# Value tiles by seven products in the pairs next to the down products, in a kernel of two transformer blocks

## Chip, core and metric

The kernel runs on one core of a Trainium2 chip. The metric is the device time of one execution in microseconds (us); a verdict compares the medians of several executions of the kernel before and after on one chip.

## The reference

Two blocks on 512 tokens of width 1024, in float32. The change touches only three of the four feed-forward layers of the second block, of width D_FF = 2816:

```python
def swiglu(h, wg, wu, wd):
    return (jax.nn.silu(h @ wg) * (h @ wu)) @ wd

def second_block(x, ...):
    for i in range(DEPTH_2):
        x = x + 0.5 * swiglu(rmsnorm_2(x, ffn_norm1[i]), ffn1_wg[i], ffn1_wu[i], ffn1_wd[i])
        ...  # attention
        x = x + 0.5 * swiglu(rmsnorm_2(x, ffn_norm2[i]), ffn2_wg[i], ffn2_wu[i], ffn2_wd[i])
    return x
```

`h @ wg` is called the gate below, `h @ wu` the value, the product with `wd` the down product.

## The kernel before

**Precision.** Every float32 operand is split into a high part in the rounded format fp32r and a low part, the rest: ACT copies the high part, DVE (for some tiles POOL) subtracts it from the source. A product is then three matmuls: high by low, low by high, high by high. H is the normed x in eight chunks of 128 rows (`Hh`, `Hl`), P the gated product (`Ph`, `Pl`).

**One list of steps.** `order` writes the whole program as one list of steps; each engine's program walks the list and does what falls to it, in the list's order. An engine waits at the head of its queue, and what stands behind waits too. So the place of a step in the list sets the order on every engine that has a part in it.

**The stages.** The four feed-forward layers are s0 to s3; s1, s2 and s3 run in `ffn_seven`. A layer has three thirds of 8, 8 and 6 chunks of 128 of the width 2816 (`THIRDS`), each with 4, 4 or 3 pairs (h, j): h is the third, j the pair. A pair is a gate tile "a" and a value tile "b" of 1024x256 weights. After the pairs of a third come four down tiles "d" (i = 0 to 3), whose products are added to x.

**Two ways to do a tile.** Done densely, a tile is two banks of 8 depths x 3 matmuls of 128x512. Done with seven products (as in Strassen's scheme: the depth in two halves, the columns in two, the tokens in two), it is 7 x 4 x 3 = 84 matmuls of 128x256. The gate tiles are done so from pair (0, 3) on; pairs (0, 0) to (0, 2) are dense (`pair_eight`), and so are all value tiles. `pair_seven` does a pair with a gate tile of the one kind and a value tile of the other. Products 4 to 7 use sums of H's blocks, which lie in the upper half of P's buffers and are made once a stage ("hc" steps, whose sources pass through the buffer Z and M).

**A seven-product tile's weights** have four pieces: 0 (two blocks of the weights as they are), 1 (two sums), 2 (a block and a difference), 3 (one more sum, in the buffer WS, which has room for one tile). Products 1 and 2 read piece 0, products 5 and 6 piece 1, products 7 and 4 piece 2, product 3 piece 3. `feed(n, ...)` puts steps for tile n in the list: "sums" is three additions of 128x512 on POOL (L2915, L2917, L2918, the step w_sum), 4 is the fourth (L2925, w_sum4, which waits for piece 0's low part), and 0 to 3 fill a piece: ACT copies the high part (L1895, L1887 for a dense value tile's halves), DVE subtracts the low (L2303, L2297).

**Within a seven-product tile**, products 1, 6, 7 and 4 gather in one bank (fx), and ACT copies it out between them (the step cp, L1920): product 6 waits for the copy of product 1 (cp1), product 7 for that of 6 (cp2), product 4 for that of 7 (cp3). DVE adds the other banks to the copies (c11 L2319, c22 L2325, c12 L2331, c21 L2337); product 3 waits for c22. POOL scales them by the norm R (rm, L2938: m = 1 is 128x256, m = 0 is 128x512), ACT applies Silu (L1925). DVE scales the value bank (L2404) and multiplies the two (glu, L2548); the step "pair" copies the result to `Ph` (ACT, L1988) and subtracts the low part (DVE, L2279). The last value bank's glu and pair are put off to the next pair as a "tail", which stands behind cp1 and ahead of cp2 in the list.

**Loads** of the raw weights go from SP into two buffers; a load waits until the tile two before it is split. The half products live in `TMP`, three places that `Ring` hands out in turn.

The order of steps in `pair_seven`, of which the new functions are variants:

```python
feed(n + 2, "sums"); prod(n, 1); prod(n, 2); cp 1; tail(); c11
prod(n, 6); cp 2; split_half(n + 1, 0); prod(n, 5, 0, 2); prod(n, 7); cp 3; prod(n, 5, 2, 4); c22
split_half(n + 1, 1); feed(n + 2, 0, 4, 1)          # plain(n + 2) in the last pair
prod(n, 4); c21; prod(n, 3); c12; rm 0; rm 1; feed(n + 2, 2, 3)   # plain(n + 3)
dense b, first bank; silu 0; silu 1; finish 0; dense b, second bank; tail: finish 1
```

Of the kernel before, what the change touches and what calls it, by code (L numbers as in the profile page):

```python
# [23 lines left out]
COMBOS = (2, 3, 3, 2, 2)  # L24
PRODUCTS = {1: (0, 0, 0, "fx"), 2: (0, 1, 1, "fz"), 3: (3, 0, 2, "fy"), 4: (2, 1, 6, "fx"), 5: (1, 0, 3, "fy"),
            6: (1, 1, 5, "fx"), 7: (2, 0, 4, "fx")}
PIECE_DONE = {0: (1, 2), 1: (5, 6), 2: (7, 4), 3: (3,)}
GAINS = {"s1": ("ffn_norm2_2", 0), "s2": ("ffn_norm1_2", 8), "s3": ("ffn_norm2_2", 8)}

# [175 lines left out]

def is_seven(tile):
    name, key = tile[0:2]
    return name[:-1] in SEVEN and name[-1] == "a" and key >= (0, FIRST_SEVEN)


def places(tiles):

    col, held, holder, regions, side = [], [], [None] * 13, [0, 1, 2], 0
    for n, (name, key, _) in enumerate(tiles):
        tag, x = name[:-1], name[-1]
        if tag not in SEVEN:
            regions = regions[1:] + regions[:1]
            pieces = [(2048 * regions[2], 2048)]
        else:
            if x != "d" and key < (0, FIRST_SEVEN):  # L220
                mid, ends, other = regions = regions[1:] + regions[:1]
                pieces = [(2048 * other, 2048)]
            elif is_seven(tiles[n]):
                pieces = [(2048 * ends + 1024 * side, 1024), (2048 * mid, 1024), (2048 * mid + 1024, 1024)]
                side = 1 - side
            else:
                region = other if x == "b" else (ends, mid, other, ends)[key[1]]
                pieces = [(2048 * region, 2048)]
            if x == "d" and key[1] == 3:
                if key[0] < 2:  # L230
                    other, ends = ends, other
                else:
                    regions = [mid, other, ends]
        col.append([c for c, _ in pieces])
        slots = [range(c // 512, (c + w) // 512) for c, w in pieces]
        if is_seven(tiles[n]):
            slots.append(range(12, 13))
        held.append([[x for j, x in enumerate(holder[s] for s in rng) if x and x not in [holder[s] for s in rng][:j]]
                     for rng in slots])
        for piece, rng in enumerate(slots):  # L240
            for s in rng:
                holder[s] = (n, piece)
    return col, held


def order(tiles):
# [9 lines left out]
    def do(*step):  # L256
        steps.append(step)
# [216 lines left out]
    def ffn_seven(tag, nver=None, after=None, after_base=0):  # L474
# [20 lines left out]
        def tail():  # L495
            while tails:
                tails.pop(0)()
# [8 lines left out]
        def pair_seven(h, j, last_pair):  # L506
# [6 lines left out]
                tmps.take(t[c])  # L513
            do("cp", n, 1, t)
            tail()
            do("c11", n, t)
            prod(n, 6)
            do("cp", n, 2, t)
# [36 lines left out]
            do("used", nb)  # L555
            tails.append(lambda: finish(h, j, 1))

        def pair_eight(j):
            begins, leads = j == 0, j == FIRST_SEVEN - 1
            ba, bb = ([(tag + x, 0, j, c) for c in range(2)] for x in "ab")  # L560
# [23 lines left out]
            dense(bb[0:1], nb, 8, "H", scaled=True)  # L584
            finish(0, j, 0)
            if leads:
                feed(na + 2, 0, 4)
            combine(COMBOS[2 * j])
            dense(bb[1:2], nb, 8, "H", kw=1)
            do("used", nb)  # L590
            feed(na + 2, 2, 3)
            tails.append(lambda: finish(0, j, 1))
            if not leads:
                tail()
# [1 line left out]
        for h, (c0, n) in enumerate(THIRDS):  # L596
            last = (tag, h) == ("s3", 2)
            if last:
                todo[:] = [lambda i=i: x_turn(i // 4, i % 4) for i in range(8)]
            for j in range(n // 2):  # L600
                if h or j >= FIRST_SEVEN:
                    assert not combos
                    pair_seven(h, j, j == n // 2 - 1)
                else:
                    pair_eight(j)
            tail()
            if h == 2:
                h_new(tag + "_after")
                do("mark", ("mfree", tag))
# [22 lines left out]
    def x_turn(half, b):  # L632
        banks.take(("b_xt", half, b))
        do("x_turn", half, b, xv[4 * half:4 * half + 4])
# [570 lines left out]
def build(nc, a, out, ctx):  # L1205
# [64 lines left out]
    def f(ap):  # L1270
        return ap.bitcast(F32)
# [1 line left out]
    def bank(name):  # L1273
        return BANK[home[name]][:, :]

    def tmp(name):
        return TMP[:, home[name], 16:528]

    def vacated(name):

        if before[name] is None:
# [105 lines left out]

    def wflat(W, x, y):
        return W[:, :, :].rearrange("p a b -> p (a b)")[:, x:y]

    def weights(n, vi):
        o, k, w, _ = tiles[n][2][vi]
# [464 lines left out]
    def act_program(act):  # L1857
# [11 lines left out]
        for kind, *s in steps:  # L1869
# [44 lines left out]
            elif kind == "cp":  # L1914
                n, k, t = s
                m = int(k == 3)
                act.wait_ge(*at(("prod", n, {1: 1, 2: 6, 3: 7}[k])))
                v = tmp(t[m]) if k == 2 else vacant(t[m])
                z = 0 if k == 1 else 256
                run(v[:, z:z + 256], bank(("fx", n))[:, 0:256], ACT.Copy).then_inc(*act_out.up(("cp", n, k)))  # L1920
            elif kind == "silu_f":
# [140 lines left out]
            elif kind == "x_turn":  # L2062
                half, b, _ = s
                act.wait_ge(*at(("b_xt", half, b)))
                all_gone("b_done")
                if "s3" in SEVEN:
                    for r in (2, 3):
                        act.wait_ge(*at(("hc_lo", "s3", r)))
                run(x_rows(half, b), bank(("b_xt", half, b)), ACT.Copy).then_inc(
# [160 lines left out]
    def dve_program(dve):  # L2230
# [50 lines left out]
        for kind, *s in steps:  # L2281
# [27 lines left out]
            elif kind == "hc":  # L2309
                tag, r = s  # L2310
                q = slice(8 + 2 * r, 10 + 2 * r)
                dve.wait_ge(*at(("hc_hi", tag, r)))
                tt(Pl[:, q, :], hc_sums(r), f(Ph[:, q, :]), ALU.subtract).then_inc(*pair_lo.up(("hc_lo", tag, r)))  # L2313
            elif kind == "c11":
                n, t = s
                v = tmp(t[0])[:, 0:256]
# [881 lines left out]
```

## Time and profile before

| | us |
|---|---|
| median of three executions | 2646.99 (2646.88 to 2649.75) |
| the profiled execution | 2647.2 |
| its span, first to last instruction | 2645.9 |
| TensorE busy in it | 2616.8 |

The profile shows one execution. PE is TensorE, DVE VectorE, ACT ScalarE, POOL GpSimd, SP the engine that issues the loads. A row of the timeline gives start and duration in us, engine, line and operation, what it writes and reads with partitions x elements, and in brackets how long the engine was idle before and what ended that. Where a row stands for several instructions, it ends in their count. A group row gives the busy time in all and the mean of one in ns. TensorE's matmuls are pipelined, so the time of one, 0.28 or 0.39 us, is longer than the distance from one to the next.

### The profile page before, as it was taken

The page shows a single profiled execution, that of the slowest core. Times are in us where ns is not written, and L with a number is a line of the kernel's source. Part 1 is how long each engine was busy: PE and PEld are TensorE (multiplying, and loading weights), DVE is VectorE, ACT ScalarE, POOL GpSimd, SP SyncE. Part 2 cuts the span into 40 slices and gives each one's busy share as a digit, 9 for nine tenths or more (in the row PEclk, how much of TensorE's full clock was granted, in tenths as well). Part 3 has the DMA queues.
Part 4 walks back from the last instruction along what each step waited for, and adds up shares of the span by engine and source line. Part 5 has one row for each costly group of instructions (what it writes and reads, how often), then busy time and mean ns, then how long its engine had stood idle before and what let it go on. Part 6 is the DMA issues. An engine that isn't in the chain of part 4 may idle for free.

```text
span 2645.9 us, 33136 instructions
## 1 busy us (share of the span) xinstructions
PE 2616.8 (99%) x13424; PEld 2228.0 (84%) x13424; DVE 1556.7 (59%) x2398; ACT 1076.6 (41%) x1782; POOL 561.6 (21%) x556
## 2 busy tenths in 40 slices
PE   9999999999999999999999999999999989999999
PEld 8888888888887788779988888888988888888888
DVE  7637547565757445356777565564646677564653
ACT  4334334342454222236754233442423586443332
POOL 0000010000021000015541323121322587323230
PEclk9999999999999999999999999999999999999999
DMA  5332325523233444454422232323333101332322
GB/s 162 114 101 87 97 80 175 171 80 111 73 103 96 108 104 92 104 103 114 111 86 94 91 113 89 103 80 96 104 103 95 56 29 33 96 105 71 127 80 80
DMA packets 276400, 259.05 MB, mean 98 GB/s; under 512 B 40324, under 2 KB 266647, under 8 KB 276247
## 3 DMA queue, kind: packets, MB, share of 16 engines
q1 hardware_dynamic: 276231, 256.93, 32.4%
q8 instruction: 106, 1.74, 0.3%
q14 instruction: 47, 0.39, 0.0%
q10 hardware_dynamic: 16, 0.00, 0.0%
HBM read 242.23 MB, written 14.68 MB: 97 GB/s over the span
## 4 chain that ended last, share of the span: by engine, by line
PE 89%; DVE 4%; ACT 3%; issue 2%; POOL 2%; POOLq 0%; ACTq 0%; DVEq 0%
PE bank L1478 26%; PE bank L1480 26%; PE bank L1479 26%; PE bank L1578 3%; PE bank L1579 3%; PE bank L1580 3%; PE bank L1666 1%; DVE Wl L2290 1%; DVE Pl L2313 0%; PE bank L1730 0%; ACT Wh L1879 0%; POOL Wl L2903 0%; ACT Z L2214 0%; POOL TMP L2944 0%; DVE bank L2404 0%
## 5 line engine op out<-in xcount | busy, mean ns | idle before, releaser
L1478 PE MATMUL bank<-Hh,Wl 128*128 128x512 f32 x1752 | 688.6, 393 | 1.2 <-DVE Hl L2356 0.8
L1480 PE MATMUL bank<-Hh,Wh 128*128 128x512 f32 x1752 | 682.2, 389 | 0.0
L1479 PE MATMUL bank<-Hl,Wh 128*128 128x512 f32 x1752 | 682.1, 389 | 0.0
L2290 DVE TENSOR_TENSOR Wl<-RAW,Wh 128x1024 fp32r<-128x1024 f32 (+1 forms) x324 | 389.9, 1247 | 148.7 <-ACT Wh L1879 148.1
L1879 ACT ACTIVATE Wh<-RAW 128x1024 fp32r<-128x1024 f32 (+2 forms) x358 | 345.2, 1015 | 274.5 <-PE bank L1480 204.9
L1478 PE MATMUL bank<-Ph,Wl 128*128 128x512 f32 x1152 | 451.9, 392 | 0.8 <-DVE Wl L2290 0.4
L1480 PE MATMUL bank<-Ph,Wh 128*128 128x512 f32 x1152 | 448.6, 389 | 0.0
L1479 PE MATMUL bank<-Pl,Wh 128*128 128x512 f32 x1152 | 448.2, 389 | 0.0
L1478 PEld LDWEIGHTS bank<-Hh,Wl 128*128 128x128 f32 x1752 | 329.1, 188 | 71.7 <-issue 1.7
L1480 PEld LDWEIGHTS bank<-Hh,Wh 128*128 128x128 f32 x1752 | 328.9, 188 | 69.0
L1479 PEld LDWEIGHTS bank<-Hl,Wh 128*128 128x128 f32 x1752 | 329.1, 188 | 68.0 <-issue 1.7
L2944 POOL TENSOR_TENSOR TMP<-TMP 128x512 f32<-128x512 f32 x56 | 78.1, 1395 | 1188.4 <-ACT TMP L1952 1187.2
L2569 DVE SCALAR_TENSOR_TENSOR X<-bank,X 128x512 f32<-128x512 f32 x168 | 114.8, 688 | 247.4 <-PE bank L1480 246.8
L1478 PEld LDWEIGHTS bank<-Ph,Wl 128*128 128x128 f32 x1152 | 216.3, 188 | 47.3 <-DVE Wl L2290 0.9
L1480 PEld LDWEIGHTS bank<-Ph,Wh 128*128 128x128 f32 x1152 | 216.3, 188 | 45.3
L1479 PEld LDWEIGHTS bank<-Pl,Wh 128*128 128x128 f32 x1152 | 216.4, 188 | 44.7 <-issue 0.2
L2404 DVE TENSOR_TENSOR bank<-bank,M 128x512 f32<-128x512 f32 x172 | 116.8, 694 | 173.8 <-PE bank L1480 166.7
L1988 ACT ACTIVATE Ph<-TMP 128x512 fp32r<-128x512 f32 x110 | 69.4, 631 | 257.7 <-DVE TMP L2548 204.6
L2279 DVE TENSOR_TENSOR Pl<-TMP,Ph 128x512 fp32r<-128x512 f32 x126 | 96.8, 768 | 81.4 <-ACT Ph L1988 80.6
L1578 PE MATMUL bank<-Ph,Wl 128*128 128x256 f32 x384 | 110.4, 288 | 4.2 <-ACT TMP L1920 4.2
L1579 PE MATMUL bank<-Pl,Wh 128*128 128x256 f32 x384 | 108.4, 282 | 0.0
L1580 PE MATMUL bank<-Ph,Wh 128*128 128x256 f32 x384 | 108.3, 282 | 0.0
(387 smaller groups left out, 3937.5 us busy)
## 6 DMA issues: line engine op xcount, KB each, us to landing
RAW<-in_ffn_wg SPq DMA_DIRECT2D x44, 1024.0 KB, 5.3
RAW<-in_ffn_wu SPq DMA_DIRECT2D x44, 1024.0 KB, 5.3
RAW<-in_ffn_wd SPq DMA_DIRECT2D x32, 1024.0 KB, 5.3
RAW<-in_w_up SPq DMA_DIRECT2D x22, 1024.0 KB, 5.1
RAW<-in_w_in SPq DMA_DIRECT2D x20, 1024.0 KB, 5.2
RAW<-in_ffn_wd SPq DMA_DIRECT2D x16, 768.0 KB, 4.4
bias_scratch<-M SPq DMA_DIRECT2D x16, 512.0 KB, 7.9
RAW<-in_w_down SPq DMA_DIRECT2D x8, 1024.0 KB, 5.2
```

What stands on the lines that cost most here:

```text
L1478: mm(o, ll, rh, start=start, stop=False)
L1479: mm(o, lh, rl, start=False, stop=False)
L1480: return mm(o, lh, rh, start=False, stop=stop)
L1578: mm(o, wl[:, rr], xh, start=begins and r == 0, stop=False, skip_group_check=True)
L1579: mm(o, wh[:, rr], xl, start=False, stop=False, skip_group_check=True)
L1580: ins = mm(o, wh[:, rr], xh, start=False, stop=r == 3, skip_group_check=True)
L1879: run(wflat(Wh, o + x, o + y), RAW[:, n % 2, x:y], ACT.Copy).then_inc(*w_hi.up(("w_hi", n, i)))
L2279: tt(Pl[:, q, :], src, f(Ph[:, q, :]), ALU.subtract).then_inc(*pair_lo.up(("p", q, ver), free=free))
L2290: tt(wflat(Wl, o + x, o + y), RAW[:, n % 2, x:y], f(wflat(Wh, o + x, o + y)), ALU.subtract).then_inc(*w_lo.up(*([("w_lo", n)] if i else [])))
L2404: tt(bank(b), bank(b), RVIEW[norm_R[nv]], ALU.mult).then_inc(*dve_out.up(("scaled", b)))
L2569: stt(X[:, c, :], bank(b), factor, X[:, c, :], ALU.mult, ALU.add).then_inc(*x_new.up(("x", ver, c), free=b))
L2944: tt(SQ, SQ, tmp(("t_sq", nv, c)), ALU.add).then_inc(*pool_out.up(("sq", nv, c), free=("t_sq", nv, c)))
```

## The change

- `BOTH` names pairs whose value tile is also done with seven products: in s1 and s2 the first and last pair of the second and third third, in s3 those of the second third. Ten pairs. `pair_both` does them, through `seven`, which is a seven-product tile with four places where other steps are put in.
- The gate and the value then are two half products each; `glu_f` multiplies them (both in SBUF), where before DVE read the value from a bank.
- `places` puts a value tile's pieces 1 and 2 where its dense form lay.
- Half products get four more places, in Z, from pair (0, 3) to the end of the stage (in s3 to the last third); ACT's copy waits for the last use of Z there.
- In pair (0, 3), whose gate tile is the first with seven products, the fill of piece 2 moves ahead of the last hc steps, and that of piece 3 behind the tail.

```diff
+BOTH = {"s1": ((1, 0), (1, 3), (2, 0), (2, 2)), "s2": ((1, 0), (1, 3), (2, 0), (2, 2)), "s3": ((1, 0), (1, 3))}
...
-    return name[:-1] in SEVEN and name[-1] == "a" and key >= (0, FIRST_SEVEN)
+    tag, x = name[:-1], name[-1]
+    return tag in SEVEN and (x == "a" and key >= (0, FIRST_SEVEN) or x == "b" and key in BOTH[tag])
...
             do("cp", n, 1, t)
             tail()
+            if (h, j) == (0, FIRST_SEVEN):
+                feed(n, 3)
             do("c11", n, t)
...
+        def seven(n, t, first, second, third, fourth):
+            prod(n, 1)
+            prod(n, 2)
+            for c in range(2):
+                tmps.take(t[c])
+            do("cp", n, 1, t)
+            first()
+            do("c11", n, t)
+            prod(n, 6)
+            do("cp", n, 2, t)
+            second()
+            prod(n, 5, 0, 2)
+            prod(n, 7)
+            do("cp", n, 3, t)
+            prod(n, 5, 2, 4)
+            do("c22", n, t)
+            third()
+            prod(n, 4)
+            do("c21", n, t, now["norm"])
+            do("rm", n, 1, t, now["norm"])
+            fourth()
+            prod(n, 3)
+            do("c12", n, t)
+            do("rm", n, 0, t, now["norm"])
+
+        def pair_both(h, j, last_pair):
+            n = next_tile(tag + "a", (h, j), 0)
+            t, u = ([(name, tag, h, j, c) for c in range(2)] for name in ("t_a", "t_b"))
+            feed(n + 1, "sums")
+            seven(n, t, tail, lambda: feed(n + 1, 0, 4), lambda: feed(n + 1, 1), lambda: feed(n + 1, 2))
+            feed(n + 1, 3)
+            nb = next_tile(tag + "b", (h, j), 0)
+
+            def finish_both(m):
+                do("glu_f", nb, m, t[m], u[m])
+                pair_p(2 * j + m, "tmp", t[m], ("glu", t[m]))
+
+            def silus():
+                for m in (1, 0):
+                    do("silu_f", n, m, t)
+                if not last_pair:
+                    feed(n + 2, "sums")
+
+            def prepare():
+                if last_pair:
+                    plain(n + 2)
+                else:
+                    feed(n + 2, 0, 4)
+
+            def prepare_more():
+                if last_pair:
+                    plain(n + 3)
+                else:
+                    feed(n + 2, 1)
+
+            seven(nb, u, silus, prepare, prepare_more, lambda: finish_both(1))
+            feed(n + 2, 2, 3)
+            tails.append(lambda: finish_both(0))
...
             if leads:
-                feed(na + 2, 0, 4)
+                feed(na + 2, 0, 4, 2)
             combine(COMBOS[2 * j])
             dense(bb[1:2], nb, 8, "H", kw=1)
             do("used", nb)
-            feed(na + 2, 2, 3)
...
+                do("mark", "z_done")
...
+                    if (h, j) == (0, FIRST_SEVEN):
+                        tmps.join(Ring((4, 5, 6, 7), home, before))
+                    (pair_both if (h, j) in BOTH[tag] else pair_seven)(h, j, j == n // 2 - 1)
...
+                if home[t[m]] > 3:
+                    act.wait_ge(*at(("hc_lo", tiles[n][0][:-1], 2)))
...
+            elif kind == "glu_f":
+                nb, m, t, u = s
+                dve.wait_ge(*at(("silu", t)))
+                dve.wait_ge(*at(("rm", nb, m)))
+                dve.wait_ge(*at(("c21", nb)))
+                tt(tmp(t), tmp(t), tmp(u), ALU.mult).then_inc(*dve_out.up(("glu", t), free=u))
```

## Rows read from the trace of the kernel before

**Rows 1.** The page's first part: busy us, share of the span, instructions.

```profile
PE 2616.8 (99%) x13424; PEld 2228.0 (84%) x13424; DVE 1556.7 (59%) x2398; ACT 1076.6 (41%) x1782; POOL 561.6 (21%) x556
```

**Rows 2.** Windows: A:B, us, busy us of PE, PEld, DVE, ACT, POOL.

```profile
1420.06:1431.76 11.70, 10.31 (x85) 10.13 (x84) 10.19 (x12) 6.63 (x10) 1.35 (x1) 1.00 0.28 92
1486.19:1496.28 10.09, 10.09 (x86) 10.09 (x85) 4.81 (x6) 5.13 (x8) 3.85 (x3) 1.00 0.00 1
...
1507.18:1517.33 10.15, 10.15 (x86) 10.12 (x84) 7.13 (x8) 5.65 (x9) 3.66 (x3) 1.00 0.00 0
1517.33:1528.24 10.91, 10.91 (x51) 9.02 (x49) 7.46 (x9) 3.30 (x5) 5.59 (x4) 1.00 0.62 194
```

**Rows 3.** PE's waits from 1390 on: total us, times, longest.

```profile
PE bank L1578 <- ACT TMP L1920: 4.2, 3, 1.4
```

**Rows 4.** Timeline of ACT at s1's first seven-product tile.

```profile
1421.44 0.63 ACT L1895 ACTIVATE WS<-RAW 128x512 fp32r<-128x512 f32 x1 [0.74 <-POOL RAW L2925]
...
1425.59 0.63 ACT L1988 ACTIVATE Ph<-TMP 128x512 fp32r<-128x512 f32 x1 [3.25 <-DVE TMP L2548]
1426.13 0.37 ACT L1920 ACTIVATE TMP<-bank 128x256 f32<-128x256 f32 x1
```

**Rows 5.** Timeline of PE in the same tile.

```profile
1426.64 0.36 PE L1578 MATMUL bank<-Ph,Wl 128*128 128x256 f32 x1 [1.39 <-ACT TMP L1920]
```

**Rows 6.** Timeline of DVE there.

```profile
1419.04 1.22 DVE L2313 TENSOR_TENSOR Pl<-Z,Ph 128x1024 fp32r<-128x1024 f32 x1
1420.17 2.32 DVE L2313 TENSOR_TENSOR Pl<-M,Ph 128x1024 fp32r<-128x1024 f32 x1
...
1424.15 0.69 DVE L2404 TENSOR_TENSOR bank<-bank,M 128x512 f32<-128x512 f32 x1
1424.87 0.69 DVE L2548 TENSOR_TENSOR TMP<-TMP,bank 128x512 f32<-128x512 f32 x1
```

**Rows 7.** Timeline of POOL there.

```profile
1419.27 2.14 POOL L2925 TENSOR_TENSOR RAW<-RAW,M 128x512 f32<-128x512 f32 x1 [13.60 <-DVE Wl L2303]
```

**Rows 8.** Timeline of ACT in s1's pair (1, 0), which starts at 1486.19.

```profile
1487.82 0.38 ACT L1920 ACTIVATE TMP<-bank 128x256 f32<-128x256 f32 x1 [7.83 <-PE bank L1580]
1490.70 0.38 ACT L1920 ACTIVATE TMP<-bank 128x256 f32<-128x256 f32 x1 [2.50 <-PE bank L1580]
1490.98 1.05 ACT L1887 ACTIVATE Wh<-RAW 128x1024 fp32r<-128x1024 f32 x1
1492.87 0.38 ACT L1920 ACTIVATE TMP<-bank 128x256 f32<-128x256 f32 x1 [0.83 <-PE bank L1580]
```

**Rows 9.** Timeline of DVE in that pair.

```profile
1493.66 0.42 DVE L2325 TENSOR_TENSOR TMP<-bank,TMP 128x256 f32<-128x256 f32 x1 [0.36 <-PE bank L1580]
...
1498.31 1.66 DVE L2303 TENSOR_TENSOR Wl<-RAW,Wh 128x1024 fp32r<-128x1024 f32 x1
1499.89 1.77 DVE L2303 TENSOR_TENSOR WS<-RAW,WS 128x512 fp32r<-128x512 f32 x1
```

**Rows 10.** Timeline of POOL in that pair.

```profile
1486.19 1.30 POOL L2915 TENSOR_TENSOR M<-RAW 128x512 f32<-128x512 f32 x1 [6.86 <-DMA RAW<-in_ffn_wg]
...
1496.74 2.15 POOL L2925 TENSOR_TENSOR RAW<-RAW,M 128x512 f32<-128x512 f32 x1 [6.62 <-DVE Wl L2303]
1498.85 3.41 POOL L2938 TENSOR_TENSOR TMP<-TMP,M 128x512 f32<-128x512 f32 x2
```

**Rows 11.** By source line: ns at the least, median, most; the first and last start.

```profile
L2303 DVE TENSOR_TENSOR WS<-RAW,WS x24: 677/1772/1781, 1423.5 to 2579.2; 128x512 fp32r<-128x512 f32 x24
...
L2279 DVE TENSOR_TENSOR Pl<-TMP,Ph x19: 691/693/1830, 1402.8 to 1679.3; 128x512 fp32r<-128x512 f32 x19
...
L1925 ACT ACTIVATE TMP<-TMP x16: 613/632/634, 1438.0 to 1671.8; 128x512 f32<-128x512 f32 x16
```

**Rows 12.** Timeline of DVE at the down tiles of s1's last third.

```profile
1680.04 1.83 DVE L2290 TENSOR_TENSOR Wl<-RAW,Wh 128x768 fp32r<-128x768 f32 x2
```

**Rows 13.** The page's loads of gate weights: KB each, us to landing.

```profile
RAW<-in_ffn_wg SPq DMA_DIRECT2D x44, 1024.0 KB, 5.3
```

More of the change, by code:

```diff
@@ L223, in places @@
             elif is_seven(tiles[n]):
-                pieces = [(2048 * ends + 1024 * side, 1024), (2048 * mid, 1024), (2048 * mid + 1024, 1024)]
+                region = mid if x == "a" else other
+                pieces = [(2048 * ends + 1024 * side, 1024), (2048 * region, 1024), (2048 * region + 1024, 1024)]
                 side = 1 - side
@@ L598, in ffn_seven @@
             if last:
+                tmps.slots, tmps.holder, tmps.i = tmps.slots[:3], tmps.holder[:3], -1
+                do("mark", "z_done")
                 todo[:] = [lambda i=i: x_turn(i // 4, i % 4) for i in range(8)]
@@ L602, in ffn_seven @@
                     assert not combos
-                    pair_seven(h, j, j == n // 2 - 1)
+                    if (h, j) == (0, FIRST_SEVEN):
+                        tmps.join(Ring((4, 5, 6, 7), home, before))
+                    (pair_both if (h, j) in BOTH[tag] else pair_seven)(h, j, j == n // 2 - 1)
                 else:
@@ L606, in ffn_seven @@
             tail()
+            if h == 2 and not last:
+                tmps.slots, tmps.holder, tmps.i = tmps.slots[:3], tmps.holder[:3], -1
             if h == 2:
@@ L1274, in bank @@
         return BANK[home[name]][:, :]
-    def tmp(name):
-        return TMP[:, home[name], 16:528]
     def vacated(name):
@@ L1389, in wflat, with tmp @@
         return W[:, :, :].rearrange("p a b -> p (a b)")[:, x:y]
+    def tmp(name):
+        i = home[name]
+        return TMP[:, i, 16:528] if i < 4 else Z[:, 512 * (i - 4):512 * (i - 3)]
     def weights(n, vi):
@@ L2066, in act_program @@
                 if "s3" in SEVEN:
+                    all_gone("z_done")
                     for r in (2, 3):
```

## The prediction

> **What bounds the kernel now.** I read the page first: TensorE is busy 99% of the span, DVE 59%, ACT 41%, POOL 21% [rows 1]. So time is won only by taking matmuls away, or by ending a wait of TensorE. Next, the stretches of one tile each, cut at the first matmul of a tile. A value tile done densely takes 10.91 us, a gate tile done with seven products 10.15 us (10.09 us where a down product came before), and the first seven-product tile of a stage 11.70 us [rows 2]. So seven products save 10.91 - 10.15 = 0.76 us a tile, and the first of each stage loses 1.55 us. The list of TensorE's waits has that loss as three waits on the copy of L1920, one a stage [rows 3]; no other seven-product tile waits. Last, I read ACT, DVE and POOL through one of the 21 us pairs that change, since there the change adds work.
>
> **The names used below.** In a pair, A is the gate tile, B the value tile, C the next pair's gate tile. P1 to P7 are products; a product is 12 matmuls, 1.44 us. cp1, cp2, cp3 are ACT's copies that release P6, P7 and P4. A fill is ACT's high part of a weight piece (0 to 3), its low the DVE subtraction behind it. Times in a pair count from its first matmul.
>
> **1. Ten value tiles with seven products.** One pair in s1's and s2's second and third thirds first and last, and s3's second third first and last: 10 x 0.76 = 7.6 us of TensorE removed. Bound from above: 0.82 us each (10.91 - 10.09).
>
> **2. First changed tile's pieces.** Before, ACT fills piece 3 at 1421.44, does cp1, then stands at the copy of the gated product of the pair before (1425.59), and only then does cp2 (1426.13) [rows 4]; P7 starts at 1426.64, 0.14 us after cp2's end [rows 5]. The gated copy waits for DVE, which had lows in front of scale (1424.15) and gating (1424.87) [rows 6]; the fill of piece 3 had waited for POOL's last sum, which ends at 1421.41 [rows 7]. The new order puts the fill of piece 2 ahead of the two Ph copies, and the fill of piece 3 behind the gated copy, still ahead of cp2. By hand: DVE has the low of piece 2 from 1419.04, where the first Pl low began, to 1420.26, the two Pl lows after it, the first held by POOL's sum until 1421.43, ending at 1422.55 and 1423.69; scale and gating end at 1425.02; the gated copy runs 1425.05 to 1425.68, then the fill of piece 3 (0.63 us, new in this place) to 1426.21, and cp2 at 1426.11. That is 0.02 us off the old 1426.13. What the shorter DVE queue gives, the moved fill takes. I take 0; bounds: -0.6 us of loss a stage, if DVE is no earlier, and 1.55 us of gain a stage, if the wait goes wholly.
>
> **3. What B costs the helpers.** B now needs what A needs: on POOL four sums of 128x512 (1.30 us each alone) and two scalings by R (3.41 us for both in the row, stretched) [rows 10]; on DVE three lows of 1024 and one of 512 and four bank additions; on ACT as many fills and three copies, and two Silu as before (0.63 us) [rows 11]. All of it is beside TensorE, if it comes in time.
>
> The rows show POOL and DVE in each other's way: DVE's lows take 1.22 us alone, but 1.66 and, for half the size, 1.77 us when POOL works [rows 9]; POOL's sum takes 2.15 us where 1.30 is usual [rows 10]. Laid side by side they take turns: a 128x1024 low holds for 1.12, a POOL operation of 512 for 1.17, of 256 for 0.62, and DVE's operations with a bank as an input (1493.66, 0.42 us) are not held [rows 9, 10]. The same pattern is in the first tile, 2.32 us of a low against 2.14 us of a sum [rows 6, 7], in the lows of L2279, 0.69 us at the median and 1.83 at most, and in those of piece 3, 0.68 at the least and 1.77 at the median [rows 11].
> The Trainium skill (SBUF — State Buffer, Who interferes with whom) says that a DVE instruction with two SBUF inputs and a GpSimd instruction that reads SBUF exclude each other for the whole instruction; the trace agrees, 1.77 against 0.68 us. By this rule the sum is the one below, 2657; with both engines free beside each other it is that of the first rival, 2641.
>
> **4. A first pair of a third (five: two in s1, two in s2, one in s3), by hand.** Offsets from the rows: cp1 at 1.63, cp2 at 4.51, the fill behind it at 4.79, cp3 at 6.68 [rows 8], c22 at 7.47 [rows 9]; a tile is 10.12, so B starts at 10.12 and C at 20.24.
> Tile A: B's first three sums are done in the down products, where POOL is idle. Low 0 ends at 7.10, sum 4 8.45, low 1 9.57, POOL's half scaling 10.19, low 2 11.31, c12 11.65, low 3 12.26, POOL's full scaling of A 13.43. TensorE loses nothing: Silu ends at 14.09, cp2 of B is due at 14.63.
> Tile B: POOL now does C's sums between A's and B's scalings: first 14.70, second 16.07, third behind C's low 0 18.36, fourth behind C's low 1 20.65, and only then B's half scaling, 21.35. DVE stands at the gating of B's second half until then and ends it at 22.09. ACT, free since 18.13, stands at the copy of that product, ends it at 22.75, and behind it are C's fills 2 and 3 (23.70, 24.23) and then cp1 of C, 24.51. Without that, cp1 would have been done at 22.25. P6 of C starts 0.14 us after cp1 (as P7 does after cp2 in [rows 4, 5]), at 24.65 and not 23.11: 1.54 us lost.
> Tile C: DVE ends the pair's low at 23.47, c12 23.81, low 2 24.95, POOL's full scaling of B 26.12, low 3 26.68, the gating of B's first half 27.29. This sits in C's tail: ACT copies it until 27.95, then cp2, 28.23, and P7 starts at 28.37 against 25.29 without any wait. So both waits together are 28.37 - 25.29 = 3.1 us a pair, 15.4 us in five. The queue recovers in the dense tile that follows (10.91 us without a product that waits for ACT).
> No row of before shows this queue. Its bounds are 0.15 us (both engines at their lone durations, rival 1) and 4 us (each POOL operation as long as the stretched ones of [rows 10]). I take 3.1, as the turns are seen in every row where the two meet.
>
> **5. A last pair of a third (five).** Here the next tiles are down weights, filled whole, with no sums, so POOL is free. Two lows before c22 put it at 18.67 at the latest against P3's need of 18.77 to start: 0 to 0.1 us. What is late is the gating: c21 of B stands behind the lows of the second down tile, so the first half's product is ready about 27.9 after the pair's start with 8-deep tiles; the down product, two columns to depth 6 first, 36 matmuls, wants it at 20.24 + 36 x 0.227 = 28.4: no loss. In the last third the tiles are 6 deep, lows 0.9 us each [rows 12], and the product is ready at 26.7, wanted at 20.24 + 24 x 0.227 = 25.7: 1.0 us, twice, 2.0 us in sum. Bounds 0 and 2 us each.
>
> **6. With one answer.** More places for products in Z, the mark z_done and the copies' wait on hc_lo: those waits are over long before (Z's blocks are done in the stage's first tile). Loads: as many and as large, landing 5.3 us after issue [rows 13], each issued a tile or more ahead; SP waits for the same lows. The two Silu stand ahead of cp2 of B with 0.5 us to spare (14.09 against 14.63).
>
> **The sum.** -7.6 + 0 + 15.4 + 2.0 + 0.1 = +9.9 us. The profiled execution took 2647.2 us, the span being 2645.9; the median is 2647.0. So 2657 us, 0.4% slower.
>
> **The rivals.**
> 1. Faster: POOL's queue keeps up. Price as worked out with lone durations: B's half scaling ends at 19.2, its gating at 20.5, cp1 of C at 23.0, and P6 is on time; P7 is 0.15 us late; the last third's down product 0.35 us. -7.6 + 0.8 + 0.7 = -6.1: 2641 us. For it: POOL is busy 21% of the span [rows 1]. Against: the stretched rows. It decides from the gating of B's second half ending before 20.6; break-even is a loss of (7.6 - 2.0) / 5 = 1.1 us a pair.
> 2. The first changed tile's wait goes: 3 x 1.55 = 4.6 us less, 2652.4. For it: the fill of piece 3, waiting for POOL, leaves its place ahead of cp1. Against: it is still ahead of cp2.
> 3. Only one of the two waits of part 4 shows: 5 x 1.5 less, 2649.4. For it: the second hangs on turns of DVE and POOL within 0.3 us.
> 4. Rivals 1 and 2 together, the change doing all it can: 2636.5.
> 5. More waits: 4 us in five pairs, 2 us in the last thirds: 2663.5.
>
> **How the numbers follow.** 0.2% is 5.3 us, about what a measurement of this kernel can tell from no change: faster is below 2641.7, slower above 2652.3. Chances: forecast (2652 to 2661) 0.50, rival 1 0.16, rival 2 0.09, rival 3 0.13, rival 4 0.05, rival 5 0.07. Rival 2 lies on the bound and goes half and half, and so does part of rival 1's spread. Faster 0.19, same 0.20, slower 0.61. The range leaves out rivals 4 and 5 and the tails: 2640 to 2662.
>
> **What would show it.** In the profile after: TensorE's waits on L1920 grow from three to thirteen or so, five on cp1 of about 1.4 us and five on cp2; POOL's scalings of B start behind four sums; L1578 stands 3.1 us idle in the second pair of a third; the first tile of a stage still takes 11.7 us; a pair with both tiles in seven products takes 20.2 us. If POOL's sums end by 18.4 us in such a pair, part 4 is wrong and the kernel is faster. If the first tile takes 10.2 us, part 2 is.

## The result, and the profile after

The changed kernel takes 2656.96 us (median of 6 runs, 2655.84 to 2657.54); the kernel before took 2647.53 on the same chip (6 runs, 2646.88 to 2649.75). The ratio is 1.0032, 95% interval 1.0022 to 1.0043: slower by 9.4 us, where the forecast was 2657.

The line numbers moved: L1578 to L1580 (products) are now L1648 to L1650, L1920 (cp1 to cp3) is L1992, L2303 and L2290 (lows) are L2376 and L2363, and POOL's sums and scalings are L2994 to L3004 and L3017. First the page's busy times, which answer [rows 1]; busy us, share of the span (2655.5 us), instructions.

```profile
PE 2608.6 (98%) x13770; PEld 2236.4 (84%) x13784; DVE 1587.5 (60%) x2438; ACT 1105.6 (42%) x1832; POOL 661.0 (25%) x616
```

TensorE is busy 8.2 us less, and the span is 9.6 us longer: matmuls went and waits came. The list of TensorE's waits from 1390 on shows which; total us, times, longest. It answers [rows 3], where three waits on cp stood, 4.2 us in all.

```profile
PE bank L1648 <- ACT TMP L1992: 10.4, 8, 1.3
PE bank L1648 <- ACT Z L1992: 6.3, 5, 1.3
PE bank L1548 <- DVE Pl L2352: 1.8, 2, 0.9
```

Thirteen waits on cp, and two on the low part of a gated product, at the two down products of a last third. The same in windows, cut at the last matmul of the norms' sums, once for the kernel before and once for after: s1, s2, the attention between s2 and s3, and s3 to the end. Columns: from:to, us, busy us of PE, PEld, DVE, ACT, POOL, TensorE's granted clock, DMA share, GB/s.

```profile
1370.63:1727.33 356.70, 355.31 (x1884) 307.51 (x1883) 205.81 (x272) 132.97 (x184) 88.38 (x63) 1.00 0.31 98
1727.33:2094.99 367.66, 366.27 (x1961) 316.47 (x1960) 211.22 (x280) 140.25 (x210) 102.76 (x81) 1.00 0.30 95
2094.99:2305.72 210.73, 196.50 (x1236) 176.90 (x1236) 143.47 (x356) 135.19 (x335) 139.97 (x170) 0.98 0.15 48
2305.72:2645.90 340.18, 336.04 (x1810) 291.49 (x1808) 182.86 (x216) 118.57 (x166) 81.06 (x56) 1.00 0.28 92
```

```profile
1370.63:1731.62 360.99, 353.59 (x2027) 312.11 (x2026) 217.29 (x288) 144.50 (x204) 128.60 (x87) 1.00 0.31 97
1731.62:2103.56 371.94, 364.56 (x2106) 321.07 (x2104) 224.50 (x296) 151.81 (x230) 142.50 (x105) 1.00 0.30 94
2103.56:2313.73 210.17, 193.49 (x1237) 173.94 (x1237) 143.28 (x356) 135.31 (x335) 139.98 (x170) 1.00 0.15 48
2313.73:2655.50 341.77, 335.26 (x1882) 293.89 (x1880) 189.06 (x224) 124.43 (x176) 100.65 (x68) 1.00 0.28 92
```

s1 is 4.29 us longer, s2 4.28, s3 1.59, and the attention, which the change doesn't touch, 0.56 shorter at a clock of 1.00 instead of 0.98. The forecast's terms give, by stage, -4 x 0.76 + 2 x 3.1 + 1.0 = 4.2 for s1 and s2, and -2 x 0.76 + 3.1 = 1.6 for s3.

Now s1's pair (1,0), which starts at 1486.09. Windows of its tiles A, B and C:

```profile
1486.09:1496.22 10.13, 10.13 (x86) 10.13 (x85) 4.85 (x7) 4.00 (x6) 2.88 (x2) 1.00 0.00 0
1496.22:1506.34 10.12, 10.12 (x86) 10.10 (x86) 5.76 (x8) 4.83 (x8) 8.55 (x6) 1.00 0.34 106
1506.34:1519.48 13.14, 10.53 (x86) 10.18 (x85) 9.48 (x12) 6.62 (x10) 4.73 (x4) 1.00 0.25 81
```

A and B run at the pace of [rows 2]: the value tile's 0.8 us (10.91 to 10.12) is won. C, which took 10.15 there, takes 13.14. In it stand P6's and P7's first matmuls (timeline of PE: start, us):

```profile
1510.65 0.36 PE L1648 MATMUL bank<-Ph,Wl 128*128 128x256 f32 x1 [1.28 <-ACT TMP L1992]
...
1514.37 0.36 PE L1648 MATMUL bank<-Ph,Wl 128*128 128x256 f32 x1 [1.33 <-ACT TMP L1992]
```

Against the usual step from one matmul to the next they are 1.44 and 1.49 us late, and so in all five first pairs: 2.93 us a pair. What ACT, DVE and POOL did meanwhile:

```profile
1508.14 0.63 ACT L2060 ACTIVATE Ph<-Z 128x512 fp32r<-128x512 f32 x1 [3.89 <-DVE Z L2392]
1508.68 1.04 ACT L1965 ACTIVATE Wh<-RAW 128x1024 fp32r<-128x1024 f32 x1
1509.63 0.61 ACT L1965 ACTIVATE WS<-RAW 128x512 fp32r<-128x512 f32 x1
1510.15 0.36 ACT L1992 ACTIVATE TMP<-bank 128x256 f32<-128x256 f32 x1
1513.32 0.63 ACT L2060 ACTIVATE Ph<-Z 128x512 fp32r<-128x512 f32 x1 [2.81 <-DVE Z L2392]
1513.86 0.37 ACT L1992 ACTIVATE TMP<-bank 128x256 f32<-128x256 f32 x1
```

```profile
1502.06 1.23 DVE L2376 TENSOR_TENSOR Wl<-RAW,Wh 128x1024 fp32r<-128x1024 f32 x1 [2.31 <-ACT Wh L1965]
...
1504.29 1.24 DVE L2376 TENSOR_TENSOR Wl<-M,Wh 128x1024 fp32r<-128x1024 f32 x1 [0.15 <-ACT Wh L1965]
...
1507.42 0.69 DVE L2392 TENSOR_TENSOR Z<-Z,TMP 128x512 f32<-128x512 f32 x1 [1.56 <-POOL TMP L3017]
...
1510.90 1.79 DVE L2376 TENSOR_TENSOR WS<-RAW,WS 128x512 fp32r<-128x512 f32 x1
1512.61 0.68 DVE L2392 TENSOR_TENSOR Z<-Z 128x512 f32<-128x512 f32 x1
```

```profile
1499.45 1.30 POOL L2994 TENSOR_TENSOR M<-RAW 128x512 f32<-128x512 f32 x1
1500.82 1.30 POOL L2996 TENSOR_TENSOR M<-M,RAW 128x512 f32<-128x512 f32 x1
1502.07 2.38 POOL L2997 TENSOR_TENSOR RAW<-RAW 128x512 f32<-128x512 f32 x1
1504.40 2.28 POOL L3004 TENSOR_TENSOR RAW<-RAW,M 128x512 f32<-128x512 f32 x1
1506.64 0.74 POOL L3017 TENSOR_TENSOR TMP<-TMP,M 128x256 f32<-128x256 f32 x1
1509.91 2.22 POOL L3017 TENSOR_TENSOR Z<-Z,M 128x512 f32<-128x512 f32 x1 [2.53 <-DVE Z L2410]
```

Read from the bottom up: POOL does C's four sums, the last two stretched to 2.38 and 2.28 us beside DVE's lows, and only then, at 1506.64, B's half scaling. DVE's gating of B's second half stands until 1507.42, ACT's copy of it until 1508.14, and behind that copy come fills 2 and 3 and then cp1, 1510.15. That is P6's wait. The second gating comes at 1512.61, behind two lows; its copy (1513.32) stands ahead of cp2 (1513.86). That is P7's wait.

### The profile page after: what moved, and what is told of

Same layout as the page of the kernel before. It is cut to its first block, busy times and chain, and to the rows that moved or that the text cites. A ratio compares the mean times of both kernels' runs of the same rounds, so it can differ in the third digit from the quotient of the medians.

```text
span 2655.5 us, 34031 instructions
## 1 busy us (share of the span) xinstructions
PE 2608.6 (98%) x13770; PEld 2236.4 (84%) x13784; DVE 1587.5 (60%) x2438; ACT 1105.6 (42%) x1832; POOL 661.0 (25%) x616
## 3 DMA queue, kind: packets, MB, share of 16 engines
q8 instruction: 109, 1.79, 0.3%
## 4 chain that ended last, share of the span: by engine, by line
PE 84%; DVE 6%; POOL 4%; ACT 4%; issue 3%; POOLq 0%; DVEq 0%; ACTq 0%
PE bank L1548 24%; PE bank L1550 24%; PE bank L1549 24%; PE bank L1648 3%; PE bank L1649 3%; PE bank L1650 3%; DVE Wl L2363 1%; PE bank L1736 1%; DVE Wl L2376 1%; POOL RAW L3004 1%; POOL Z L3017 1%; ACT Wh L1949 0%; ACT Ph L2060 0%; DVE Pl L2386 0%; PE bank L1800 0%
## 5 line engine op out<-in xcount | busy, mean ns | idle before, releaser
L1548 PE MATMUL bank<-Hh,Wl 128*128 128x512 f32 x1592 | 626.2, 393 | 1.2 <-DVE Hl L2435 0.8
L1550 PE MATMUL bank<-Hh,Wh 128*128 128x512 f32 x1592 | 619.9, 389 | 0.0
L1549 PE MATMUL bank<-Hl,Wh 128*128 128x512 f32 x1592 | 619.8, 389 | 0.0
L2363 DVE TENSOR_TENSOR Wl<-RAW,Wh 128x1024 fp32r<-128x1024 f32 (+1 forms) x324 | 392.5, 1255 | 139.4 <-ACT Wh L1949 138.7
L1548 PEld LDWEIGHTS bank<-Hh,Wl 128*128 128x128 f32 x1592 | 299.0, 188 | 65.8 <-issue 1.7
L1550 PEld LDWEIGHTS bank<-Hh,Wh 128*128 128x128 f32 x1592 | 298.8, 188 | 62.8
L1549 PEld LDWEIGHTS bank<-Hl,Wh 128*128 128x128 f32 x1592 | 299.0, 188 | 62.1 <-issue 1.7
L1648 PE MATMUL bank<-Ph,Wl 128*128 128x256 f32 x544 | 157.0, 289 | 16.8 <-ACT TMP L1992 10.4
L1649 PE MATMUL bank<-Pl,Wh 128*128 128x256 f32 x544 | 153.6, 282 | 0.0
L1650 PE MATMUL bank<-Ph,Wh 128*128 128x256 f32 x544 | 153.4, 282 | 0.0
L3004 POOL TENSOR_TENSOR RAW<-RAW,M 128x512 f32<-128x512 f32 x34 | 60.8, 1788 | 245.7 <-DVE Wl L2376 245.7
```

What stands on the lines that cost most here:

```text
L1548: mm(o, ll, rh, start=start, stop=False)
L1549: mm(o, lh, rl, start=False, stop=False)
L1550: return mm(o, lh, rh, start=False, stop=stop)
L1648: mm(o, wl[:, rr], xh, start=begins and r == 0, stop=False, skip_group_check=True)
L1649: mm(o, wh[:, rr], xl, start=False, stop=False, skip_group_check=True)
L1650: ins = mm(o, wh[:, rr], xh, start=False, stop=r == 3, skip_group_check=True)
```

## The experiments

Each run is the changed kernel with one edit, unless it says otherwise. In the edits `follows_both` holds for C, the gate tile behind a first pair, and `late` for the tiles whose tail (the gating of the pair before, its copy and its low) is moved. Each ratio is to the kernel before on the chip of that run, where its median is 2647.3 to 2648.4 us. The expectations start from 2656.96 us, so they, and the times of two runs, compare to about 1 us.

**1. Only the last pairs.**

```diff
-BOTH = {"s1": ((1, 0), (1, 3), (2, 0), (2, 2)), "s2": (...), "s3": ((1, 0), (1, 3))}
+BOTH = {"s1": ((1, 3), (2, 2)), "s2": ((1, 3), (2, 2)), "s3": ((1, 3),)}
```

> Only the five last pairs of a third keep seven products for their value tile; the five first pairs are as before. Theory (the cost sits in the pair after a first pair, in two waits of 1.44 and 1.49 us): 2657.0 - 5 x 2.93 + 5 x 0.76 = 2646.1 us. Rival (each value tile by seven products costs the same wherever it stands): half of the ten tiles' effect on 2647.5, so about 2652 us.

Measured: 2646.05 us, 0.9991 of before (0.9982 to 1.0001). As expected: the first pairs bring the loss; without them the change is no slower than the kernel before.

**2. Short sums.** Part of C's weights is left out.

```diff
+                if follows_both(tiles[n]):
+                    a11, a21, a22, n1, n2 = (x[:, :, 0:8] for x in (a11, a21, a22, n1, n2))
...
+                if follows_both(tiles[n]):
+                    a12, n2 = a12[:, :, 0:8], n2[:, :, 0:8]
```

> The change, but POOL's four sums for the gate tile behind a first pair do 8 of each 128 columns (that part of the weights is left out, so the output is not the reference's). Theory (POOL's scalings of the value tile come too late because they stand behind these sums): POOL's half scaling ends near 19 us after the pair's start and not at 21.3, both waits go, 2657.0 - 14.6 = 2642.4 us. Rival (ACT has too much to do ahead of the copies, whatever POOL does): 2655 us or more.

Measured: 2651.81 us, 1.0014 (1.0005 to 1.0024). Half a miss: P6's wait falls from 1.44 to 0.50, P7's stays at 1.48. Timelines of POOL, DVE and ACT in the same pair (start 1485.47) say why:

```profile
1503.61 0.74 POOL L3026 TENSOR_TENSOR TMP<-TMP,M 128x256 f32<-128x256 f32 x1 [0.53 <-DVE TMP L2409]
1508.37 2.22 POOL L3026 TENSOR_TENSOR Z<-Z,M 128x512 f32<-128x512 f32 x1 [4.01 <-DVE Z L2415]
```

```profile
1503.68 1.75 DVE L2381 TENSOR_TENSOR Wl<-M,Wh 128x1024 fp32r<-128x1024 f32 x1 [0.15 <-ACT Wh L1970]
1505.35 0.41 DVE L2421 TENSOR_TENSOR TMP<-bank,M 128x256 f32<-128x256 f32 x1
...
1509.35 1.79 DVE L2381 TENSOR_TENSOR WS<-RAW,WS 128x512 fp32r<-128x512 f32 x1
1511.06 0.68 DVE L2397 TENSOR_TENSOR Z<-Z 128x512 f32<-128x512 f32 x1
```

```profile
1511.77 0.63 ACT L2065 ACTIVATE Ph<-Z 128x512 fp32r<-128x512 f32 x1 [2.81 <-DVE Z L2397]
1512.31 0.37 ACT L1997 ACTIVATE TMP<-bank 128x256 f32<-128x256 f32 x1
```

The half scaling is done at 1504.35, 18.9 into the pair, but it now holds C's second low (1.75 us), and c21 and the gating stand behind that low: 0.9 us are won at the gating (21.1 for 22.0), not the 2.4 of the scaling. And the second wait has no sum in its way: full scaling of B 2.22 us, beside it two lows, the gating behind them, its copy ahead of cp2.

**3. Short lows.** Again a part of C's weights is left out.

```diff
+                if follows_both(tiles[n]) and piece < 2:
+                    low, src, high = ((x[:, 0:64] if piece else x[:, :, :, 0:8]) for x in (low, src, high))
```

> The change, but DVE's low parts of pieces 0 and 1 of the gate tile behind a first pair do 64 of 1024 columns (the rest of these low parts is left out). POOL's work is whole. Theory (POOL and DVE hold each other up): POOL's third and fourth sum take 1.3 us and not 2.3, its half scaling ends near 19.4, the wait on cp1 goes and some 1.2 us of the one on cp2 stay: 2657.0 - 5 x 1.8 = 2648 us. Rival (POOL's queue alone is too long): its operations keep their times and the kernel stays at 2657 us.

Measured: 2648.02 us, 1.0001 (0.9991 to 1.0010). As expected: P6's wait is gone and 1.2 us of P7's stay. With DVE's lows away POOL's third and fourth sum of C take 1.37 and 1.29 us, where after has 2.38 and 2.28: without the turns of the two engines the first wait doesn't come. (That it can also go with the turns left as they are is seen in 10.)

```profile
1501.69 1.37 POOL L3005 TENSOR_TENSOR RAW<-RAW 128x512 f32<-128x512 f32 x1
1503.02 1.29 POOL L3012 TENSOR_TENSOR RAW<-RAW,M 128x512 f32<-128x512 f32 x1
```

**4. The first tile's tail behind cp2.** Here `late` holds for the first seven-product tile of a stage alone.

```diff
             do("cp", n, 1, t)
-            tail()
-            if (h, j) == (0, FIRST_SEVEN):
-                feed(n, 3)
...
             do("cp", n, 2, t)
+            if late:
+                tail()
+                feed(n, 3)
```

> The change, but in the first tile by seven products of a stage the tail and the fill of piece 3 stand behind cp2. Theory (P7 waits there because cp2 stands behind the tail's copy in ACT's queue): the three waits of 1.46, 1.46 and 1.28 us go, 2657.0 - 4.2 = 2652.8 us, and the tile takes 10.1 to 10.2 us. Rival (P7 waits for DVE's low part of piece 2 or for the H sums): no change, 2657 us.

Measured: 2656.06 us (1.0030, 1.0019 to 1.0041), 0.9 better, not 4.2. The three waits of P7 go, but P4 now waits for cp3 by 0.43, 0.43 and 0.23 us, as the copy, fill 3 and the value tile's fill stand ahead of cp3. That leaves 3.1 of gain, of which the attention between s2 and s3, untouched by the edit, takes 2.0 at a lower clock (210.17 us at 1.00 in the kernel after):

```profile
2102.02:2314.16 212.14, 199.25 (x1237) 179.46 (x1236) 143.71 (x356) 135.35 (x335) 140.07 (x170) 0.97 0.15 47
```

**5. Every late tail behind c22.** The tiles of 4, and C too; the fill of piece 3 is between cp1 and cp2.

```diff
             do("c22", n, t)
+            if late:
+                tail()
             do("split_half", n + 1, 1)
```

> The whole change, but in the first seven-product tile of a stage and in the five gate tiles behind a first pair (tile C), the gated product of the tile before is multiplied, copied and given its low part behind c22, and no longer ahead of cp2; the fill of piece 3 is the one thing between cp1 and cp2. If the wait of P7 is the queueing of that gated copy ahead of cp2, all P7 waits go (5 x 1.48 in tile C and 4.2 in the first tiles), and cp1 of C, with one fill of 0.54 us less ahead of it, is 0.5 us earlier (5 x 0.54 off P6's wait): 2656.96 - 7.4 - 4.2 - 2.7 = 2642.7 us. Rival, the wait is of what comes first to be late, and P4 now waits for cp3 as it did by 0.43 us where only the first tiles were turned: eight tiles by 0.4, 2645.9. Rival, the tail's place is nothing and the lows on DVE are what is late: 2654 or more.

Measured: 2659.59 us, 1.0047 (1.0034 to 1.0061): a miss. P7 doesn't wait any more, and P6's wait falls to 0.91 to 1.00, as expected, but the value tile behind waits now, in eight places, since its second low now stands behind the tail on DVE and ACT. I had taken it that a dense tile can start on its first half. Its first matmul waits for both (the list of waits; eight, longest 1.9 us):

```profile
PE bank L1557 <- DVE Wl L2379: 11.9, 8, 1.9
```

**6. No second down tile ahead of a last pair's gating.**

```diff
-                if last_pair:
-                    plain(n + 3)
-                else:
+                if not last_pair:
                     feed(n + 2, 1)
```

> The whole change, but in the last pairs the second down tile is not split ahead of c21 of the value tile; it is split behind the pair's tail. If the 1.04 us in which the last third's down product waits is the DVE time of those two lows ahead of c21 and the gating, the two waits (2.07 us) go: 2654.9 us, and nothing else moves. Rival, the second down tile is then late itself, and as much or more is lost one tile further on: 2657 or more.

Measured: 2655.41 us, 1.0032 (1.0019 to 1.0044); 1.6 better, and both waits on L2352 are gone. As expected.

**7. Sums early, in a buffer of their own.**

```diff
+            if not last_pair:
+                feed(n + 2, "sums")
             seven(n, t, tail, ...)
...
+    def sums_of(n):
+        return mflat(0, 2) if tiles[n][0][-1] == "a" else mflat(2, 4)
```

> The whole change, but the sums of a value tile have a buffer of their own, so that C's first three sums run at the start of tile A, where POOL is idle for 10 us, and C's fourth runs behind the half scaling of B. If the sums ahead of the half scaling make cp1 of C late, P6's wait goes wholly or to the 0.5 us that were left with short sums (5 x 0.94 to 1.44); P7's wait stays at 1.4 to 1.5, as the gated copy is still ahead of cp2: 2649.8 to 2652.3, 2651 taken. Rival, the forecast's reading, in which one queue of POOL makes both waits: 2656.96 - 14.6 = 2642.4. Rival, turns of DVE and POOL cost the same wherever the sums are: 2655 or more.

Measured: 2655.81 us, 1.0031 (1.0019 to 1.0044): a miss. P6's wait only falls from 1.44 to 1.06; P7's stays, as expected. C's fourth sum, which I had put behind the half scaling, now runs against the gating, which takes 1.27 us and not 0.69; the gating's copy and two fills are still ahead of cp1. POOL, then DVE:

```profile
1505.17 2.28 POOL L3012 TENSOR_TENSOR RAW<-RAW,M 128x512 f32<-128x512 f32 x1
```

```profile
1506.73 1.27 DVE L2398 TENSOR_TENSOR Z<-Z,TMP 128x512 f32<-128x512 f32 x1
```

**8. Edits 5, 6 and 7 together.**

> The three edits together: the tail behind c22, no second down tile in the last pairs, the sums with two buffers. If the three causes add, none of the added waits is left: 2656.96 - 14.6 - 2.1 - 4.2 = 2636.1 us, a ratio of 0.9957 to the kernel before. Rival, a later wait takes the place of some of them (P4 on cp3, or the dense value tile's lows): up to 2641.

Measured: 2655.00 us, 1.0031 (1.0018 to 1.0043): a miss, by the same step as 5. The value tile's wait is there eight times, 11.9 us, and P6 still waits 0.54. In two first tiles the 2.06 us of that wait are followed by matmuls at a lower clock, with a start every 0.43 us in place of 0.23 (granted 0.50):

```profile
1433.00:1436.40 3.40, 3.40 (x10) 2.63 (x9) 1.50 (x3) 0.00 (x0) 1.82 (x2) 0.50 1.03 348
```

**9. The tail behind both halves of the value tile's split.** Fills 2 and 3 stay ahead of cp1.

```diff
             do("split_half", n + 1, 1)
             assert now["split"] == n + 1
             now["split"] += 1
             load()
+            tail()
```

A tail that isn't late has been put in behind cp1 already, so here only the late ones are left.

> The whole change, but in the first seven-product tile of a stage and in the five tiles C the gated product of the tile before comes behind both halves of the value tile's split, so nothing of it stands ahead of cp2, cp3 or a low that the value tile waits for; fills 2 and 3 stay ahead of cp1. If the second wait is that queueing, P7's waits go (5 x 1.48 and 4.2 in the first tiles) and P6's stay at 1.44: 2656.96 - 11.6 = 2645.4 us. Rival, the wait only moves on once more, as it did to the value tile (1.3 to 2.1 us a place) when the tail stood behind c22: 2655 or more.

Measured: 2648.23 us, 0.9999 (0.9990 to 1.0009), 8.7 better. In the five C's P7's wait is gone, and the first tiles' too; P6's stay at 1.44 to 1.52. The list of waits on cp, which holds P6's five and one in the pair behind C:

```profile
PE bank L1656 <- ACT TMP L2000: 4.5, 4, 1.4
PE bank L1656 <- ACT Z L2000: 2.6, 2, 1.3
```

Of the 2.8 us that are missing, 1.0 are three waits of 0.18, 0.28 and 0.58 in the pair behind C, and 1.0 the attention (211.21 us at 0.98, for 210.17).

**10. Fills 2 and 3 behind cp1 too, with edit 6.**

```diff
+            else:
+                feed(n, 2, 3)
             do("c11", n, t)
...
-            feed(n + 2, 2, 3)
             tails.append(lambda: finish_both(0))
```

> As the run before, and fills 2 and 3 of C behind cp1, and no second down tile ahead of the last pair's gating; POOL's sums as in the change. If the waits are queueing in order on ACT and not POOL's work as such, cp1 of C ends at 22.75 + 0.23 = 22.98 of the pair, when it is due, and all that was added goes: 2656.96 - 14.6 - 2.1 - 4.2 = 2636.1 us, 0.9957 of the kernel before. Rival, POOL's queue ahead of the half scaling still makes cp1 late, by 0.5 us or more a pair: 2638.6 or more. Rival, the fill of piece 2 behind cp1 makes P4 late: 2640.

Measured: 2644.31 us, 0.9986 (0.9976 to 0.9995). P6 doesn't wait any more, with POOL's sums as they were: the order on ACT was enough for that. But the low of piece 2 is late now, 0.93 us in each C (it is P7, not P4, that waits for it):

```profile
1511.96 0.39 PE L1655 MATMUL bank<-Ph,Wl 128*128 128x256 f32 x1 [0.77 <-DVE Wl L2383]
```

and in two last pairs the tail of the tile ahead stands before cp2, 1.18 and 1.08 us: the same queueing, one pair on.

**11. Edit 10 with the early sums of 7.**

> As the run before, and the sums of C early through a second buffer. If the order on ACT was all that was wrong, this adds nothing: 2636.1 us. If POOL's sums ahead of the half scaling still cost, it is faster than the run before by 0.5 us a pair, 2.5 us.

Measured: 2641.33 us, 0.9975 (0.9966 to 0.9984). It is 3.0 us faster than 10. The sums do add something: the low of piece 2 is late by 0.59 and no longer 0.93 us, which is 1.7 in five C's. Another 0.8 is the attention (211.26 to 210.42), which the edit doesn't touch.

**12. As 11, with C's fourth sum again ahead of the half scaling, its fill of piece 2 again ahead of cp1, and the tail of a pair behind cp2 in the pairs with two seven-product tiles.**

```diff
+            def behind_cp2():
+                tail()
+                feed(n + 1, 0, 4)
+
-            seven(n, t, tail, lambda: feed(n + 1, 0, 4), ...)
+            seven(n, t, lambda: None, behind_cp2, ...)
```

> As the run before (tail behind the value tile's split, no second down tile in the last pairs, sums early in a second buffer), with the two waits that it left taken by their own order: C's fourth sum again ahead of the half scaling of B, while DVE has a gap, and C's fill of piece 2 again ahead of cp1, so that its low is in time for P4 (five waits of 0.59 us); and in a first or last pair the tail of the pair before comes behind cp2, not ahead of it (1.20 and 1.09 us in s1's and s2's last pairs, 0.24 in s1's second third). If each of these is a place in a queue, all go but some 0.2 us for cp3 behind the tail's copy: 2641.33 - 3.0 - 2.1 = 2636.2 us. Rival, the helpers are out of time in these tiles and the wait moves on again: 2640 or more.

Measured: 2636.23 us, 0.9954 (0.9940 to 0.9967): 12 us faster than the kernel before, and as expected to 0.1 us. Of the waits on cp, 0.29 and 0.24 us are left in all. Page and windows of s1, s2 and s3:

```profile
PE 2607.6 (99%) x13784; PEld 2236.6 (85%) x13784; DVE 1598.1 (61%) x2438; ACT 1105.4 (42%) x1832; POOL 657.7 (25%) x616
```

```profile
1371.52:1724.18 352.66, 352.52 (x2028) 312.11 (x2027) 221.41 (x288) 144.27 (x204) 127.07 (x87) 1.00 0.30 99
1724.18:2087.69 363.51, 363.43 (x2106) 320.97 (x2104) 228.46 (x296) 151.63 (x230) 140.96 (x105) 1.00 0.29 96
...
2297.81:2635.30 337.49, 334.73 (x1882) 293.88 (x1880) 190.94 (x224) 124.53 (x176) 100.48 (x68) 1.00 0.27 93
```

The work of ACT, DVE and POOL is that of the kernel after, to 1%; their order, with a second buffer for the sums, is 20.7 us (2656.96 to 2636.23).

## Why the prediction was right, point by point

**Part 1, ten tiles by 0.76 us.** Right. In the kernel of experiment 12 s1 is 4.04 us shorter than before (356.70 to 352.66), s2 4.15, s3 2.69; take off the first tile's 1.55 in each, and 2.5, 2.6 and 1.1 us are left for four, four and two tiles; with the waits of 0.29 and 0.24 that remain in s1 and s2 that is 0.70, 0.71 and 0.57 us a tile, 6.8 in all. So 0.76 was a little too much.

**Part 2, the first tile.** Right: 0.09 us were won in s1, 0.08 in s2 and 0.27 in s3, where 0 was taken. The gated copy runs 1424.99 to 1425.62, the moved fill to 1426.13 and cp2 starts at 1426.04; by hand they were 1425.05 to 1425.68, 1426.21 and 1426.11. ACT, then P7's first matmul on PE, in the kernel after:

```profile
1424.99 0.63 ACT L2060 ACTIVATE Ph<-TMP 128x512 fp32r<-128x512 f32 x1 [2.91 <-DVE TMP L2627]
...
1426.04 0.36 ACT L1992 ACTIVATE TMP<-bank 128x256 f32<-128x256 f32 x1
```

```profile
1426.55 0.35 PE L1648 MATMUL bank<-Ph,Wl 128*128 128x256 f32 x1 [1.30 <-ACT TMP L1992]
```

Experiments 4 and 9 show that this wait goes with the tail's place: with the tail behind cp2 P7 doesn't wait.

**Part 3, the turns of DVE and POOL.** Right. A low of 0.68 us took 1.79, a sum of 1.30 took 2.28 and 2.38. The third sum ends at 1504.45, 1.16 us after the low beside it (1503.29), the fourth 1.15 after its low (1505.53): nearly all of its work comes when the low is done. With the lows cut short (3) the sums take 1.37 and 1.29. With the sums cut short (2) the meeting moves on: the second low takes 1.75 us beside the half scaling, for 1.24 in the kernel after. The Trainium skill (SBUF — State Buffer, Who interferes with whom) names the condition, both inputs in SBUF; the traces agree, since c21 and c22, with an input from a bank, take 0.41 to 0.42 us in all of these queues, and the gating, with both inputs in SBUF, 0.69 us alone and 1.27 beside a sum.

**Part 4, the first pairs.** Right, and 6% too large: 2.93 us a pair against 3.1. Laid against the pair's start, the half scaling ends at 21.29 (by hand 21.35), the gating at 22.02 (22.09), cp1 at 24.42 (24.51), P6 starts at 24.56 (24.65), the second gating ends at 27.20 (27.29), P7 starts at 28.28 (28.37). The chain came some 0.1 us early, and each of the two waits is shorter by about as much (1.44 and 1.49, for 1.54 and 1.54). One step was wrong in the experiments' expectations, not here: that the second wait would go with the first. It doesn't hang on the sums (2), and each wait goes by its own place on ACT: the fills ahead of cp1 (10) and the tail ahead of cp2 (9). The sign at the end of the forecast, sums that end by 18.4 us make the kernel faster, asked too little: in 2 they end at 17.6 and the kernel is still no faster than before.

**Part 5, the last pairs.** Right: 1.04 and 1.03 us in the last thirds (by hand 1.0), none elsewhere, and gone when the lows of the second down tile leave DVE's queue (6).

**Part 6 and the sum.** No other wait came in s1 to s3. By the profile, 5 x 2.93 + 2.07 - 0.44 = 16.3 us of waits came; less the 6.8 of part 1 and the 0.6 of the attention that is 8.9, where the span grew by 9.6. A likely place of the other 0.7 us is the step behind each wait: the second matmul of P6 starts 0.20 us after the first (1510.65 and 1510.85), where 0.12 is usual. That is 0.07 us in each of ten waits and 0.11 in the two of L2352, 0.9 in all; the account is not exact to 0.2. That the time came within 0.1 us is in part luck, as errors cancel: the gain was taken 0.8 too high and the waits 1.2 (17.5 with the first tile at 0), and by the medians the kernel grew by 9.4, not 9.9, from 2647.5, not 2647.0. The range, 2640 to 2662, would have held rivals 1 to 3 too; it is the times inside the tiles that bear the forecast out.

**The rivals.** Rival 1 (POOL keeps up, 2641) fell twice over: POOL does not keep up, and where its sums were cut to a sixteenth (2) P7's wait stayed, so quick sums alone don't bring 2641 in this order of ACT's work. Rival 2's saving (4.6 us) was there to be had by the tail, not by the fill. Rivals 3 and 5 did not come: both waits of part 4 are in all five pairs, and no longer than worked out. Rival 4's number, 2636.5, is what experiment 12 reaches, by another way: POOL's half scaling ends at 20.3 of the pair (start 1485.52) with the sums early, and not at the rival's 19.2, and what waits for POOL stands behind the copies that TensorE needs.

```profile
1504.12 1.72 POOL L3033 TENSOR_TENSOR TMP<-TMP,M 128x256 f32<-128x256 f32 x1
```

## What to carry to other kernels

When the engine that bounds is waiting for a short operation, list what stands ahead of that operation in its in-order queue: an entry there that itself waits (here a copy of a product that DVE and POOL had not finished) passes its delay on. Here moving it behind took both waits on cp away (10 and 12), where making its producers faster (2 and 3) left 1.2 to 1.5 us of the second. Each such move needs the due time of what it now stands ahead of; several of the moves here only sent the wait on to the next operation in the queue, and the one to just ahead of the second half of the value tile's split (5) lost more than it gained. A change that gains by the tile and loses by the queue should be tried with its parts apart: one half of this one was already no slower than the kernel before.

## What the runs showed of the hardware

After some waits of TensorE more is lost than their length. In experiments 5 and 8 waits of 2.06 us at the first tile were followed, four times of six, by matmuls with a start every 0.43 us in place of 0.23, at a granted clock of 0.50 (the window in 8), which is the level of 1.2 GHz: seven matmuls from 1433.24 on took 3.0 us where 7 x 0.23 = 1.6 is usual. After the ten waits of 1.32 to 1.67 us in the same two runs nothing of it is seen. That the wait brings the lower clock isn't shown: behind two of the six the clock stayed at 1.00.

The attention between s2 and s3 takes 210.1 to 212.1 us in these kernels, none of which changes it. The granted clock goes with it in part: it is 1.00 in the kernels after and of experiment 12 (210.17 and 210.12 us), 0.98 in the kernel before (210.73), 0.98 and 0.97 in experiments 9 and 4 (211.21 and 212.14), but 0.98 in experiment 3 too, where the attention takes 210.15. A gain of 1 or 2 us is therefore better read from the stage's own window than from the whole time.
